# A grouped state-space scan moved in front of the next transposes, its skip term moved to ScalarE

### Which function is being tuned?

```python
xbc = jax.nn.silu(causal_dwconv(xbc, ssm_conv_w, ssm_conv_b))
xs, bm, cm = jnp.split(xbc, [SSM_INNER, SSM_INNER + SSM_GROUPS * SSM_STATE], axis=-1)
dt = jax.nn.softplus(dt_raw + ssm_dt_bias)
a_neg = -jnp.exp(ssm_A_log)
...
acs = jnp.cumsum(dt * a_neg, axis=1)
decay = jnp.exp(jnp.where(causal, acs[:, :, None] - acs[:, None, :], -jnp.inf))
cb = jnp.einsum('blgn,bsgn->blsg', cc, bc)
y = jnp.einsum('blsg,blsgh,bsghp->blghp', cb, decay, x * dt)
y = y + d_skip[:, None] * x
...
o_ssm = gated_group_rms_norm(y, z, ssm_norm_g)      # norm per group of y * silu(z)
```

### Which lines change?

The scan of group g - 1 now follows the z chunks of group g, directly in front of that group's transposes; the last scan keeps its place. The decay sums of group 0 stay between the halves of a chunk. ScalarE writes the skip term into `y_sum` at the end of each group, with four activations of 128 x 256. VectorE adds the scan to all of it with one operation instead of four. `exponents` is no longer cut in halves: a group's first block follows both z splits, its second the memory-query split (in group 0 both blocks still stand ahead of that split). VectorE activates x before it takes up the scan's result, and sums the squares before the last split of the group.

```diff
-            def rest_of_group(g, between=None):
+            def rest_of_group(g, between=None, scan_behind=None):
                 r = 2 * g + 1
                 gemm_cols(pe, r, 0, tok_hi, tok_lo, between=between)
                 gemm_cols(pe, r, 1, tok_hi, tok_lo)
+                if scan_behind is not None:
+                    scan(scan_behind)
                 pe.wait_ge(conv_done, 3 * g + 3)
...
                 gemm_cols(pe, 2 * g, 2, tok_hi, tok_lo)
-                scan(g)
-                rest_of_group(g)
+                rest_of_group(g, scan_behind=g)
...
-                if not first:
-                    exponents(g, 0, range(0, HPG // 2))
-                    if not last:
-                        load_acs(g + 1)
                 for s in range(2):
                     act.wait_ge(gemm_done[s], r + 2)
                     act.wait_ge(conv_done, 3 * g + s + 1)
                     act.activation(tanh_a[:, s], halves(s), ACT.Tanh, scale=0.5).then_inc(z_tanh, 1)
                     split_hi(act, r + 2, s)
-                    if first:
-                        if s == 0:
-                            act.wait_ge(acs_out, 16 * NT)
-                            load_acs(0)
-                        for t in range(NT) if s else ():
-                            exponents(g, t, range(HPG))
-                            if t == 0:
-                                load_acs(1)
-                    elif s == 0:
-                        exponents(g, 0, range(HPG // 2, HPG))
-                    else:
-                        squares(g)
-                        exponents(g, 1, range(HPG))
+                    if first and s == 0:
+                        act.wait_ge(acs_out, 16 * NT)
+                        load_acs(0)
+                exponents(g, 0)
+                if not last:
+                    load_acs(g + 1)
+                if first:
+                    exponents(g, 1)
+                else:
+                    squares(g)
+                skip(g)
                 act.wait_ge(gemm_done[2], r + 2)
                 act.activation(qm[:, bass.ds(2 * g, 2), :], halves(2), ACT.Copy).then_inc(bank_free[2], 1)
                 split_hi(act, r + 2, 2)
+                if not first:
+                    exponents(g, 1)
                 act.wait_ge(seg_ready, 2 * g + 2)
                 act.activation(decay[:], decay[:], ACT.Exp, scale=-1.0).then_inc(decay_ready, 1)
 
-            def exponents(g, t, heads):
+            def skip(g):
+
+                act.wait_ge(conv_done, 3 * g + 3)
+                for c in range(GT):
+                    a = act.activation(y_sum[:, c, :], conv_o[:, 2 + c, :], ACT.Copy,
+                                       scale=cols_skip[:, bass.ds(GT * g + c, 1)])
+                a.then_inc(y_step, 1)
+
+            def exponents(g, t):
 
                 act.wait_ge(acs_in, 16 * g + 16)
-                if heads[0] == 0 and t == 0:
-                    act.wait_ge(y_mm, g)
+                act.wait_ge(y_mm, g)
...
             def scan_out(n):
 
+                dve.wait_ge(y_step, 2 * n - 1)
                 dve.wait_ge(y_mm, n)
-                for c in range(GT):
-                    dve.scalar_tensor_tensor(y_sum[:, c, :], conv_o[:, 2 + c, :],
-                                             cols_skip[:, bass.ds(GT * n - GT + c, 1)],
-                                             ps[:, 6 + c // 2, (c % 2) * T:(c % 2 + 1) * T], ALU.mult,
-                                             ALU.add).then_inc(y_step, 1)
-                dve.wait_ge(y_step, GT * n)
+                both = y_sum[:].rearrange("p (b c) t -> p b (c t)", b=2)
+                dve.tensor_tensor(both, ps[:, 6:8, :], both, ALU.add).then_inc(y_step, 1)
+                dve.wait_ge(y_step, 2 * n)
...
                 if not first:
+                    activate(1)
+                activate(2)
+                if not first:
                     scan_out(g)
                     dve.wait_ge(v_ready, g)
-                    activate(1)
-                activate(2)
                 silu_z(0)
                 silu_z(1)
...
+                if not first:
+                    sum_squares(g)
                 split_lo(dve, r + 2, 2)
                 dve.wait_ge(cb_masked, g + 1)
                 dve.wait_ge(decay_ready, g + 1)
                 dve.tensor_tensor(decay[:], decay[:], cb[:].unsqueeze(1).to_broadcast([P, HPG, 3 * P]),
                                   ALU.mult).then_inc(decay_cb, 1)
-                if not first:
-                    sum_squares(g)
```

More of the change, by code:

```diff
@@ L1040, in group @@
                 split_hi(act, r + 2, 2)
+                if not first:
+                    exponents(g, 1)
                 act.wait_ge(seg_ready, 2 * g + 2)
                 act.activation(decay[:], decay[:], ACT.Exp, scale=-1.0).then_inc(decay_ready, 1)
-            def exponents(g, t, heads):
+            def skip(g):
[5 more added lines that the diff above has]
+            def exponents(g, t):
                 act.wait_ge(acs_in, 16 * g + 16)
-                if heads[0] == 0 and t == 0:
-                    act.wait_ge(y_mm, g)
+                act.wait_ge(y_mm, g)
                 c, first = ((slice(0, T), 0), (slice(T, T + P), P))[t]
-                for h in heads:
+                for h in range(HPG):
                     at = bass.ds(HPG * g + h, 1)
@@ L1053, in exponents @@
                                        bias=acs_s[:, t, at], scale=-1.0)
-                if heads[-1] == HPG - 1:
-                    a.then_inc(seg_ready, 1)
+                a.then_inc(seg_ready, 1)
             def squares(n):
```

### Where does the old version spend its time?

The page is one execution under the profiler, slowest core; times in us unless marked ns, Lnnn a source line. Parts: engine busy times, 40 slices in busy tenths (PEclk is TensorE's granted clock), DMA queues, the critical chain, the costliest instruction groups (busy, mean ns, idle before and its releaser), DMA issues.

```text
span 682.5 us, 11412 instructions
## 1 busy us (share of the span) xinstructions
PE 674.4 (99%) x4505; PEld 616.6 (90%) x4505; DVE 494.0 (72%) x618; ACT 370.8 (54%) x461; POOL 9.7 (1%) x21
## 2 busy tenths in 40 slices
PE   9999999999999999999999999999999999999996
PEld 6999999999999988999888888888899999999995
DVE  6886979696866766777754655556688777777796
ACT  6568767767455544555533333443466555555552
POOL 0000000000100000000000000000000000000001
PEclk9999999999999999999999999999999999999999
DMA  9775868569195446545566655565446555555521
GB/s 299 238 259 176 247 206 262 163 215 323 64 265 174 149 160 232 174 142 174 176 214 216 216 192 183 195 221 183 167 125 205 187 185 187 184 188 185 195 85 62
DMA packets 99599, 130.92 MB, mean 192 GB/s; under 512 B 5615, under 2 KB 73708, under 8 KB 98924
## 3 DMA queue, kind: packets, MB, share of 16 engines
q1 hardware_dynamic: 98020, 125.27, 56.9%
q10 hardware_dynamic: 1544, 5.16, 2.2%
HBM read 129.31 MB, written 2.68 MB: 193 GB/s over the span
## 4 chain that ended last, share of the span: by engine, by line
PE 96%; DVE 1%; ACT 1%; DMA 1%; POOL 0%; issue 0%; POOLq 0%; SPq 0%; DVEq 0%; ACTq 0%
PE ps L364 30%; PE ps L365 30%; PE ps L366 30%; PE ps L676 1%; DMA x_nat<-x 1%; PE ps L713 1%; PE ps L419 1%; PE ps L661 1%; PE ps L677 1%; PE ps L696 1%; DVE w_lo L336 0%; DVE h_nat L1738 0%; PE ps L704 0%; PE ps L695 0%; ACT w_hi L332 0%; PE ps L715 0%
## 5 line engine op out<-in xcount | busy, mean ns | idle before, releaser
L336 DVE TENSOR_TENSOR w_lo<-w_raw,w_hi 128x2048 fp32r<-128x2048 f32 x107 | 244.7, 2288 | 90.2 <-ACT w_hi L332 90.2
L332 ACT ACTIVATE w_hi<-w_raw 128x2048 fp32r<-128x2048 f32 x107 | 204.3, 1910 | 100.5 <-PE ps L366 93.9
L364 PE MATMUL ps<-tok_hi,w_hi 128*128 128x256 f32 x864 | 246.8, 286 | 0.4 <-DVE tok_lo L1300 0.4
L365 PE MATMUL ps<-tok_lo,w_hi 128*128 128x256 f32 x864 | 244.4, 283 | 0.0
L366 PE MATMUL ps<-tok_hi,w_lo 128*128 128x256 f32 x864 | 244.4, 283 | 0.0
L364 PEld LDWEIGHTS ps<-tok_hi,w_hi 128*128 128x128 f32 x864 | 165.6, 192 | 2.0 <-DVE w_lo L1294 0.8
L365 PEld LDWEIGHTS ps<-tok_lo,w_hi 128*128 128x128 f32 x864 | 165.7, 192 | 0.4
L366 PEld LDWEIGHTS ps<-tok_hi,w_lo 128*128 128x128 f32 x864 | 165.6, 192 | 0.0
L364 PE MATMUL ps<-w_hi,tok_hi 128*128 128x512 f32 x128 | 50.2, 392 | 0.0
L365 PE MATMUL ps<-w_lo,tok_hi 128*128 128x512 f32 x128 | 49.9, 390 | 0.0
L366 PE MATMUL ps<-w_hi,tok_lo 128*128 128x512 f32 x128 | 49.8, 389 | 0.0
(11 more groups left out here) (268 smaller groups left out, 1002.3 us busy)
## 6 DMA issues: line engine op xcount, KB each, us to landing
w_raw<-w_in SPq DMA_DIRECT2D x94, 512.0 KB, 4.8
w_raw<-w_ffn_up SPq DMA_DIRECT2D x44, 512.0 KB, 4.5
w_raw<-w_ffn_down SPq DMA_DIRECT2D x22, 512.0 KB, 4.0
w_raw<-w_mem_kv SPq DMA_DIRECT2D x16, 512.0 KB, 4.6
w_raw<-w_br_ssm SPq DMA_DIRECT2D x16, 512.0 KB, 4.9
acs_b<-acs_d ACTq DMA_DIRECT2D x4, 1024.0 KB, 6.6
w_raw<-w_br_attn SPq DMA_DIRECT2D x8, 512.0 KB, 5.0
w_raw<-w_br_mem SPq DMA_DIRECT2D x8, 512.0 KB, 4.5
```

What stands on the lines that cost most here:

```text
L332: act.activation(w_hi[:, s, :], w_raw[:, s, :], ACT.Copy).then_inc(hi_ready[s], 1)
L336: dve.tensor_tensor(w_lo[:, s, :], w_raw[:, s, :], w_hi[:, s, :].bitcast(F32), ALU.subtract).then_inc(lo_ready[s], 1)
L364: pe.matmul(o, a[0], b[0], start=start, stop=False, **kw)
L365: pe.matmul(o, a[0], b[1], start=False, stop=False, **kw)
```

### How long did it take before?

| quantity | value |
|---|---|
| time, median of 3 runs | 684.44 us (684.40 to 684.89) |
| the profiled execution: time, span | 684.38 us, 682.5 us |
| TensorE busy (PE) | 674.4 us, 99% |
| VectorE busy (DVE) | 494.0 us, 72% |
| ScalarE busy (ACT) | 370.8 us, 54% |
| TensorE's share of the chain that ended last | 96% |
| granted TensorE clock | 0.999 of full speed |

### What happened to the run time?

The kernel needs nearly the same time, 0.29% more.

The changed kernel takes 686.37 us (median of 8 runs, 685.71 to 687.79), the kernel before 684.40 us beside it: a ratio of 1.0029, interval 1.0020 to 1.0038. It is slower by 1.97 us.

What follows compares the result with a forecast made beforehand. TensorE, busy 99% of the span, was taken to bound the kernel; -0.75 us for switches and +1.3 us for a wait gave +0.55 us, about 685.0 us, range 683.5 to 686.8 us.

Steps and rivals of the forecast that it cites:

- the wait: Before the first z chunk of group 1: TensorE waits about 1.3 us for VectorE's split, delayed by group 0's skip term.
- the gain: At three scans moved next to transposes: shared fp32r/fp32 switches save 0.25 us each, 0.75 us in all.
- the loss: The forecast's cost side: TensorE waiting at group 1's first z chunk, +1.3 us.
- Just in time: In the later groups and at the last scan: the later decay product arrives just in time, so no wait was added.
- The offload itself: Skip term moved to ScalarE: what VectorE saves by one addition instead of four lies off TensorE's path.

### Why was the prediction right on the wait and wrong on the gain?

The prediction was 685.0 us, with no change by the bound of 0.2% as the likeliest case. Measured were 686.37 us against 684.40 us, slower by 0.29%. The time lies inside the range of 683.5 to 686.8 us, but toward its slow end, and the outcome is the one that had a chance of 0.28, slower by over 0.2%. That it still falls into the range is owed to the range's width: the loss was seen, the gain was not there.

**The main cause.** A weight chunk is split in two steps, ScalarE's rounding (`w_hi`) and then VectorE's rest (`w_lo`). TensorE waits in front of the first z chunk of group 1 for VectorE's step, and the wait comes from one placement: ScalarE writes the skip term of group 0 ahead of a weight rounding that VectorE sits idle for. With only that skip term moved behind the exponential of the decay matrix, the wait is gone and the kernel took 684.85 us, against 686.32 us for the changed kernel beside it; that is 1.47 us back of the 1.97 us lost.

**That a wait would arise, where, and how long: right.** The step was: the skip term costs 1.69 us on ScalarE, all behind it shifts by as much, and the scan no longer stands in front of that z chunk to cover it, so TensorE waits about 1.3 us. The trace has a wait of 1.33 us at that very place, and 1.1 us in another execution. Neither half would do alone. Before, the split ended 3.2 us ahead of its z chunk, at 66.90 us; TensorE's row in the kernel before:

```profile
70.11 0.38 PE L364 MATMUL ps<-tok_hi,w_hi 128*128 128x256 f32 x1
```

The skip term took 1.7 us of this and the scan's move 2.8 us. With the scan put back to its old place, the split ended 1.05 us early; with the skip term put late, 0.81 us early. With the four activations of group 0 doubled, TensorE's waits grew to 3.04 us. What the prediction left out is the transfer of the decay sums at the head of this chain: in the six traced executions, of both kernels and of three variants, ScalarE waited between 2.51 and 3.57 us for it, and all that follows on ScalarE moves with it. The wait of 1.1 us instead of 1.33 us fits this, as the transfer was waited for 0.20 us less.

**What the wait costs: a little too small.** The trace's 1.33 us runs from the end of the last matmul's row. By starts, that matmul's successor came 1.61 us later (69.02 to 70.63 us) where 0.12 us is the pace, and the next step was 0.22 us in place of 0.12 us. So the interruption cost 1.49 + 0.10 = 1.59 us. The Trainium skill bears on such rows (Perfetto Trace Analysis, section Tensor Engine Instruction): the end time of a TensorE instruction is estimated from its size and not observed. The trace does not contradict that: rows of 0.28 us start 0.12 us apart, so a row's end does not tell when the next matmul can start.

**The gain from the scan's new place: wrong.** This is the step that failed. The prediction read 0.13 us on leaving the scan and 0.21 us on entering it as the price of changing between fp32r and fp32 work, and took 0.25 us a scan, 0.75 us in all, as saved beside the transposes. The 0.21 us holds TensorE's ordinary step of 0.12 us, so these two readings bound the changes by 0.13 + 0.09 = 0.22 us, less than what was taken. Measured, each of the two groups without a wait takes 39.03 us instead of 39.06 us, 0.03 us saved. The steps belong to the scan itself, whatever follows: 0.80 us lie between the start of its last part and the next work, be it a chunk or a transpose. The transposes paid no such price on entry that could be shared: in the kernel before they started 0.12 us after the last chunk matmul, the ordinary pace.

```profile
120.67 0.28 PE L366 MATMUL ps<-tok_hi,w_lo 128*128 128x256 f32 x1
120.79 1.04 PE L661 MATMUL ps<-square_c,conv_o 128*128 128x128 f32 x8
```

What the move saved is a slow first step of a chunk behind the scan, 0.22 us instead of 0.12 us (109.17 to 109.39 us before); the transposes gave most of it back, 1.51 us behind a scan (124.16 to 125.67 us) instead of 1.44 us (120.79 to 122.23 us). With 1.59 us lost and three times 0.03 us gained, the sum is +1.50 us, and the traced stretch from group 0's transposes to the last scan is 1.49 us longer.

**Just in time: right at the last scan, far from close in the later groups.** The prediction expected the later decay product to arrive just in time at both places. In the later groups it ends 17.6 us ahead of its scan (103.78 and 121.36 us for group 1; before, 97.82 and 106.37 us), as the scan itself now stands later. At the last scan, which kept its place, it is close: in the changed kernel the last decay product ends at 181.74 us and the scan that needs it starts at 182.15 us, 0.4 us later; before, there were 2.9 us between the two (175.83 and 178.73 us). With the scan put back and all else left as changed, what ScalarE and VectorE now do, and in which order, made that last scan wait 0.43 us.

**The offload itself saved no time that a trace shows.** On VectorE the four operations of a group took 1.65 us and the one addition takes 1.23 us; on ScalarE the skip term adds 1.69 us. The Trainium skill's rule (ScalarE: Activation LUTs, section Rules for kernel authors) is to leave multiplications to VectorE and not ScalarE. The trace points the same way: one operation of VectorE took 0.47 us for multiplication and addition together, one of ScalarE 0.49 us for the multiplication alone. And VectorE was not the limit: in the changed kernel it idled up to 4.9 us in front of that addition.

**What stays open.** The median rose by 1.97 us, the traced stretch from group 0's transposes to the last scan by 1.49 us, and the fastest runs (685.71 and 684.24 us) lie 1.47 us apart. With the skip term of group 0 late, the stretch is 0.08 us shorter than before and the median still 0.40 us higher, with an interval (0.9999 to 1.0016) that includes no change. Behind the stretch every trace takes about 501.0 us, so what is left lies at the kernel's start or in executions that were not traced. TensorE reached the stretch 1.93 us late in one execution of the changed kernel and 0.61 us in another, but within 0.15 us of the kernel before in the three variants (skip term late, scan put back, activations doubled), which keep most of the change. That speaks for the single execution as the cause; with one trace of each variant it is not shown. A late transfer can add to it: with the longest wait for it, 3.57 us, the split of the kernel with the late skip term would end about 0.25 us after its use, an estimate from its margin of 0.81 us at a wait of 2.51 us.

### What carries over to other kernels?

When one engine is busy throughout and its order alone changes, look up, for every piece of work that is moved, what it was covering: the slack of the next operand is its end against its use, and moved work takes its own length out of it. Work handed to an engine with idle time should go behind whatever another engine is waiting for; the same 1.7 us cost 1.5 us of the kernel in one place and made TensorE wait for nothing three operations later. And a longer step at the border of two kinds of work is not yet a price of changing between them: look at the same kind of work at another border first.

### What did the runs show of the hardware?

TensorE's clock at the start was a surprise. In the first traced execution of the changed kernel, TensorE stood idle for 1.85 us from about the sixth microsecond on, waiting for a table of constants to land:

```profile
7.82 0.43 PE L588 MATMUL ps<-bias_s 33*8 33x128 f32 x6 [1.85 <-DMA bias_s<-bias_cols]
8.18 3.25 PE L599 MATMUL ps<-square_c,x_nat 128*128 128x128 f32 x14
```

Then the granted clock stood at half, as the windows show (stretch; length; busy of PE, PEld, DVE, ACT, POOL; granted clock; DMA share; GB/s):

```profile
6.00:8.00 2.00, 0.18 (x6) 0.11 (x6) 0.70 (x1) 0.53 (x2) 0.55 (x1) 1.00 1.11 312
8.00:10.00 2.00, 2.00 (x15) 1.82 (x10) 1.68 (x4) 1.24 (x2) 0.00 (x0) 0.51 0.79 158
10.00:12.00 2.00, 2.00 (x12) 1.72 (x11) 1.16 (x3) 1.78 (x6) 0.00 (x0) 0.63 0.96 263
```

TensorE was busy for 0.18 us of the window from 6 to 8 us and throughout the next ones. The 0.51 is close to the lower level, 1.2 GHz; the 0.63 holds some time at 2.4 GHz, and the window from 12 to 14 us has 1.00 again. The 14 transposes of x (L599) took 3.25 us there and 2.01 us in the kernel before, whose windows have 1.00. In the other traced execution of the changed kernel, TensorE waited 0.67 us and 1.05 us between the sixth and the eleventh microsecond, and the clock stayed at 1.00.

Idle time inside the steady work did not lower it either: around the wait of 1.33 us at 70 us the windows have 1.00, and so they have around the wait of 2.36 us with the skip term's work doubled.
